# Powers of two for the weight chunks: bounds from products of their own bits on TensorE instead of sums and maxima

## The diff under test

The bound of a chunk is now made on TensorE. `chunk_bound` takes the upper 16 bits of each float32 weight, once read as bfloat16 and once as float16, and multiplies the two, 128 columns by 128 columns, summing 32 such products in one PSUM area; VectorE takes the diagonal (`chunk_diagonal`), TensorE spreads it by a product with ones, and `power_above` turns the sum's bits into those of a power of two. The gains g are bounded separately, once (`gains_top`, `gains_bound`). `chunk_sum`, `out_sum`, `chunk_top` and `chunk_rows` go. In body 0 the bound of chunk c + 1 stands ahead of project(c), its spread within project(c), VectorE makes the next factor between the low halves (`low_and_factor`), and the memory's transposes and products come after project(2) and project(3). In body 1 the bounds of both output chunks come after project(0), and the high and low halves of output chunk 6 come earlier on ScalarE and VectorE. The row spreads of the first two tiles use another PSUM bank.

```diff
+BOUND_SLOPE = 8.0 / 9
+BOUND_BASE = 13.6 * 2 ** 23
+LEAST = 1e-30
...
-            def chunk_sum(c):
-
-                st = STAGE[c]
-                act.wait_ge(stage_loaded[st], 16 * STAGE[:c + 1].count(st))
-                if c:
-                    act.wait_ge(w_sum, c)
-                if c > 1:
-                    act.wait_ge(w_top, c - 1)
-                n_rest = (KD - KT) * GC
-                act.activation(sum_waste[:, 0:n_rest], stage[st][:, KT:, :].rearrange("p k n -> p (k n)"), ACT.Abs,
-                               accum_out=row_max[:, c % 2, KT:KT + 1]).then_inc(w_sum, 1)
...
-            def out_sum(c, parts=range(3)):
-
-                loaded = 16 * STAGE[:c].count(STAGE[c])
-                act.wait_ge(stage_loaded[STAGE[c]], loaded + (16 if c == 6 else 32))
-                if c == 6:
-                    act.wait_ge(w_lo, highs(4))
-                for i, ks in enumerate((slice(0, 4), slice(4, 6), slice(6, KD))):
-                    if i not in parts:
-                        continue
-                    if c == 7 and i:
-                        have(act, s["x_sq"], 2)
-                    act.wait_ge(w_sum, 6 + OUT_SUMS * (c - 6) + i)
-                    n_sum = (ks.stop - ks.start) * GC
-                    act.activation(wo_waste[:, 0:n_sum], staged_out(c, ks).rearrange("p k n -> p (k n)"), ACT.Abs,
-                                   accum_out=out_rows[:, c - 6, i:i + 1]).then_inc(w_sum, 1)
...
                 if first:
                     chunk_high(0)
-                    chunk_sum(1)
-                    chunk_sum(2)
+                    row_squares()
                     chunk_high(1)
-                    chunk_sum(3)
-                    row_squares()
                 def key_halo():
...
                 if early:
-                    out_sum(6)
                     key_halo()
+                    row_squares()
+                    chunk_high(6, 0)
...
                 if first:
+                    memory_rows()
                     chunk_high(3)
-                    memory_rows()
-                    chunk_sum(5)
                 if early:
                     act.wait_ge(fail_ones, 1)
                     sigmoids(1)
-                    out_sum(7, (0,))
-                    row_squares()
+                    chunk_high(6, 1)
                 if isinstance(n, int) and n == 2:
                     chunk_high(7, 0)
...
-                if isinstance(n, int) and n < 0:
-                    chunk_sum(0)
...
-            def chunk_top(c):
-
-                st = STAGE[c]
-                dve.wait_ge(stage_loaded[st], 16 * STAGE[:c + 1].count(st))
-                if c == 0:
-                    dve.wait_ge(const_loaded, 16)
-                    dve.tensor_copy(g_rows[:, 0:KT], g_in[:, 0:KT])
-                    w_next(dve.tensor_reduce(g_rows[:, KT:KT + 1], g_in[:, KT:], AX.X, ALU.max, apply_absolute_value=True))
-                w_next(dve.tensor_reduce(row_max[:, c % 2, 0:KT], stage[st][:, 0:KT, :], AX.X, ALU.max,
-                                         apply_absolute_value=True))
-
-            def chunk_rows(c):
-
-                rows = row_max[:, c % 2, :]
+            def gains_top():
+
+                dve.wait_ge(const_loaded, 16)
+                w_next(dve.tensor_reduce(g_max[:, :], g_in[:, :], AX.X, ALU.max, apply_absolute_value=True))
+                dve.wait_ge(ident_moved, 32)
+                dve.tensor_scalar(g_diag, ident[:, :], g_max[:, :], None, ALU.mult).then_inc(w_top, 1)
+
+            def gains_bound():
+
+                dve.wait_ge(w_wide, 1)
+                w_next(dve.tensor_reduce(g_max[:, :], HEADS[:, 0:P], AX.X, ALU.max))
+                w_next(dve.tensor_scalar(g_max[:, :], g_max[:, :], LEAST, None, ALU.max))
+                w_next(dve.tensor_scalar(g_max[:, :].bitcast(U32), g_max[:, :].bitcast(U32), EXPONENT, None, ALU.bitwise_and))
+                dve.tensor_scalar(g_un[:, :], g_max[:, :], 2.0, None, ALU.mult)
+                w_next(dve.reciprocal(g_top[:, :], g_max[:, :]))
+                w_next(dve.tensor_scalar(g_top[:, :], g_top[:, :], TOP / 2, None, ALU.mult))
+
+            def chunk_diagonal(c):
+
                 dve.wait_ge(w_sum, c + 1)
-                w_next(dve.tensor_tensor(rows, rows, g_rows[:, :], ALU.mult))
-                w_next(dve.tensor_reduce(w_max[:, :], rows, AX.X, ALU.max, apply_absolute_value=True))
                 if c:
-                    dve.wait_ge(w_wide, c)
-                dve.tensor_scalar(w_diag, ident[:, :], w_max[:, :], None, ALU.mult).then_inc(w_top, 1)
+                    dve.wait_ge(w_wide, c + 1)
+                dve.scalar_tensor_tensor(w_diag, SMALL[:, 0:P], LEAST, ident[:, :], ALU.add, ALU.mult).then_inc(w_top, 1)
+
+            def power_above(power, sums):
+
+                w_next(dve.tensor_scalar(power.bitcast(I32), sums.bitcast(I32), BOUND_SLOPE, BOUND_BASE, ALU.mult, ALU.add))
 
             def chunk_factor(c):
 
-                dve.wait_ge(w_wide, c + 1)
+                dve.wait_ge(w_wide, c + 2)
                 w_next(dve.tensor_reduce(w_top_row[:, :], HEADS[:, 0:P], AX.X, ALU.max))
-                w_next(dve.tensor_scalar(w_exp[:, :], w_top_row[:, :], 1e-30, None, ALU.max))
+                power_above(w_exp[:, :], w_top_row[:, :])
                 w_next(dve.tensor_scalar(w_exp[:, :].bitcast(U32), w_exp[:, :].bitcast(U32), EXPONENT, None, ALU.bitwise_and))
                 w_next(dve.reciprocal(w_inv[:, :], w_exp[:, :]))
                 at = ORDER[c]
                 undo = 1.0 / TOP / XTOP
                 if at == G_V:
                     undo /= VDOWN * WTOP
-                dve.tensor_scalar(unscale[:, at:at + 1], w_exp[:, :], undo, None, ALU.mult)
+                dve.tensor_scalar(unscale[:, at:at + 1], w_exp[:, :], g_un[:, :], undo, ALU.mult, ALU.mult)
                 if c >= 2:
                     dve.wait_ge(w_hi, highs(c - 2))
-                dve.tensor_scalar(g_scaled[:, c % 2, :], g_in[:, :], w_inv[:, :], TOP, ALU.mult, ALU.mult
+                dve.tensor_scalar(g_scaled[:, c % 2, :], g_in[:, :], w_inv[:, :], g_top[:, :], ALU.mult, ALU.mult
                                   ).then_inc(w_factor, 1)
 
-            def chunk_low(c, part=None):
+            def chunk_low(c, part=None, some=range(KD)):
 
                 dve.wait_ge(w_factor, min(c, 6) + 1)
                 for i, ks in enumerate(pieces(c)):
-                    if part not in (None, i):
+                    if part not in (None, i) or i not in some:
                         continue
                     dve.wait_ge(w_hi, highs(c) - len(pieces(c)) + i + 1)
                     factor = g_scaled[:, c % 2, i:i + 1] if c < 6 else out_factor[:, c - 6:c - 5]
                     dve.scalar_tensor_tensor(pair_of(c, 1, ks), staged(c, ks), factor, pair_of(c, 0, ks),
                                              ALU.mult, ALU.subtract).then_inc(w_lo, 1)
 
-            def out_rows_top():
-
-                dve.wait_ge(w_sum, 6 + OC * OUT_SUMS)
-                w_next(dve.tensor_reduce(gain_top[:, :], out_rows[:, :, :], AX.X, ALU.max))
+            def out_diagonals():
+
+                dve.wait_ge(w_sum, 6 + OC)
                 for c in range(OC):
-                    last = dve.tensor_scalar(out_diag[:, c, :], ident[:, :], gain_top[:, c:c + 1], None, ALU.mult)
+                    last = dve.scalar_tensor_tensor(out_diag[:, c, :], SCORE[0][:, c * P:(c + 1) * P], LEAST, ident[:, :],
+                                                    ALU.add, ALU.mult)
...
+                def low_and_factor(c):
+
+                    chunk_low(c, some=range(0, 3))
+                    chunk_diagonal(c + 1)
+                    chunk_low(c, some=range(3, 6))
+                    chunk_factor(c + 1)
+                    chunk_low(c, some=range(6, KD))
+
                 if first:
-                    chunk_low(0)
-                    chunk_top(1)
-                    chunk_rows(1)
-                    next_factor(1)
-                    memory_turned(0)
-                    chunk_low(1)
-                    next_factor(2)
...
                 if first:
-                    chunk_low(2)
-                    memory_turned(1)
-                    next_factor(3)
+                    low_and_factor(2)
                 if early:
                     memory_values_split()
+                    out_diagonals()
                     memory_keys_turned()
+                    out_chunk_factors()
                     convolution(1)
...
                     if isinstance(n, int) and n < 0:
-                        chunk_rows(0)
+                        gains_bound()
+                        chunk_diagonal(0)
+                        chunk_factor(0)
                     if spreads(n + 1):
                         scale_rows()
-                    if isinstance(n, int) and n < 0:
-                        chunk_factor(0)
                     rows_low()
-                if early:
-                    chunk_low(6, 0)
                 if third:
```

(148 more changed lines are left out.)

25 lines of the change are left out of this document (4 added, 21 removed).

## The program it belongs to

```python
D_MODEL, SEQ, HEAD_DIM = 1024, 4096, 64      # one layer, 256 memory tokens, batch 1
def hybrid_layer(x, mem, norm_g, w_in, ..., w_mem_kv, w_out):
    h = rmsnorm(x, norm_g)
    proj = h @ w_in                           # w_in 1024 x 3072: six chunks of 512 columns
    sb_q, sb_k, sb_v, sb_gate, lru_x, lru_gate, xa_q, xa_gate = split(proj)
    q, k = rmsnorm per head of sb_q, sb_k
    sb_out = stick_breaking_attention(q, k, sb_v)          # 8 heads x 64, causal
    xc = causal_depthwise_conv(lru_x, conv_w, conv_b)      # width 4
    lru_out = rg_lru(xc, w_rg, b_rg, w_ig, b_ig, lambda)   # 4 blocks x 64, scan over time
    xa_out = memory_cross_attention(xa_q, mem, mem_g, w_mem_kv, ...)   # 4 heads x 64
    y = concat([sb_out * silu(sb_gate), lru_out * silu(lru_gate), xa_out * silu(xa_gate)])
    return x + y @ w_out                      # w_out 1024 x 1024: two chunks of 512 columns
```

## Where the time went without the edit

| | |
|---|---|
| time, median of 3 runs | 1538.61 us (1537.68 to 1539.49) |
| the profiled execution, time and span | 1536.46 us, span 1534.7 us |
| granted TensorE clock, mean | 0.992 |
| busy share of the span | TensorE 97%, VectorE 69%, ScalarE 61%, GpSimd 20% |
| first projection product of body 0 starts | 19.51 us |
| last projection product of body 0 starts | 77.40 us |
| TensorE products of the loop's kind, start to start at full clock | 0.216 us (float16, 512 columns), 0.43 us (float32, 512 columns) |

### Profiler output for the unedited kernel

How to read it: one execution, slowest core, us unless ns; L and a number is a source line. 1 busy time by engine, 2 the same in 40 slices (tenths; PEclk the granted TensorE clock), 3 DMA queues, 4 the chain that set the end, 5 groups by cost and what they waited for, 6 DMA issues and landing times.

```text
span 1534.7 us, 31219 instructions
## 1 busy us (share of the span) xinstructions
PE 1484.5 (97%) x11404; PEld 720.4 (47%) x11404; DVE 1051.4 (69%) x1907; ACT 935.3 (61%) x1721; POOL 309.1 (20%) x305
## 2 busy tenths in 40 slices
PE   4989999999999999999999999999999999999987
PEld 2444444444444444444444444444444444444443
DVE  6989766676666676666667666667666666766683
ACT  6888555665555676555566555567655557655570
POOL 3122112222211222111222221122221122212120
PEclk9999999999999999999999999999999999999998
DMA  9445646545645645554654564564555465456444
GB/s 364 194 133 109 152 105 144 121 118 136 147 108 125 141 115 123 140 135 104 144 120 116 136 146 110 125 140 114 123 142 133 105 145 120 116 135 147 107 103 125
DMA packets 443337, 205.84 MB, mean 134 GB/s; under 512 B 412000, under 2 KB 412448, under 8 KB 442144
## 3 DMA queue, kind: packets, MB, share of 16 engines
q1 hardware_dynamic: 443008, 205.18, 55.1%
q10 hardware_dynamic: 288, 0.13, 0.0%
HBM read 55.53 MB, written 50.53 MB: 69 GB/s over the span
## 4 chain that ended last, share of the span: by engine, by line
PE 87%; DVE 3%; DMA 3%; ACT 3%; SPq 2%; issue 1%; ACTq 0%; DVEq 0%
PE bank L1850 26%; PE bank L1852 26%; PE bank L1851 26%; DMA wo_pair<-in_w_in 2%; SPq L507 2%; PE bank L2057 2%; PE bank L1898 2%; PE bank L1922 1%; PE bank L1949 1%; PE bank L1940 1%; PE bank L1993 0%; PE bank L1834 0%; PE bank L1988 0%; PE bank L1990 0%; PE bank L1989 0%
## 5 line engine op out<-in xcount | busy, mean ns | idle before, releaser
L1850 PE MATMUL bank<-w_pair,x_hi 128*128 128x512 f16 x1528 | 581.2, 380 | 10.5 <-DVE w_pair L1274 4.6
L1851 PE MATMUL bank<-w_pair,x_hi 128*128 128x512 f16 x1528 | 580.3, 380 | 0.0
L1852 PE MATMUL bank<-w_pair,x_lo 128*128 128x512 f16 x1528 | 580.1, 380 | 0.0
L1013 ACT ACTIVATE q_raw<-bank,unscale 128x512 f32<-128x512 f32 x32 | 22.0, 687 | 375.0 <-PE bank L1852 372.5
L1850 PEld LDWEIGHTS bank<-w_pair,x_hi 128*128 128x128 f16 x1528 | 149.6, 98 | 189.8 <-issue 11.8
L1852 PEld LDWEIGHTS bank<-w_pair,x_lo 128*128 128x128 f16 x1528 | 149.8, 98 | 181.3 <-issue 1.7
L1851 PEld LDWEIGHTS bank<-w_pair,x_hi 128*128 128x128 f16 x1528 | 149.8, 98 | 169.7 <-issue 2.1
L1850 PE MATMUL bank<-wo_pair,y_hi 128*128 128x512 f16 x480 | 181.9, 379 | 0.6 <-issue 0.6
L1851 PE MATMUL bank<-wo_pair,y_hi 128*128 128x512 f16 x480 | 181.9, 379 | 0.0
L1852 PE MATMUL bank<-wo_pair,y_lo 128*128 128x512 f16 x480 | 181.9, 379 | 0.0
L764 POOL TENSOR_TENSOR fail_and_take<-fail_and_take,seen 128x512 f32<-128x512 f32 x32 | 40.6, 1269 | 689.0 <-ACT fail_and_take L916 689.0
(11 more groups left out here) (271 smaller groups left out, 2438.2 us busy)
## 6 DMA issues: line engine op xcount, KB each, us to landing
xy<-in_x SPq DMA_DIRECT2D x32, 512.0 KB, 4.6
spare<-in_x SPq DMA_DIRECT2D x31, 512.0 KB, 4.2
out<-spare SPq DMA_DIRECT2D x30, 512.0 KB, 2.9
gate_kept<-gate SPq DMA_DIRECT2D x32, 256.0 KB, 2.2
v_kept<-v_sb SPq DMA_DIRECT2D x32, 256.0 KB, 2.1
fail_and_take<-v_sb SPq DMA_DIRECT2D x64, 128.0 KB, 2.4
q_kept<-q_t SPq DMA_DIRECT2D x32, 256.0 KB, 4.0
k_kept<-k_t SPq DMA_DIRECT2D x32, 256.0 KB, 4.4
```

Of the source, the lines that this page charges most:

```text
L1850: pe.matmul(dst, hi[:, k, :], pair[:, 0, k, :], start=k == 0, stop=False)
L1851: pe.matmul(dst, hi[:, k, :], pair[:, 1, k, :], start=False, stop=False)
L1852: last = pe.matmul(dst, lo[:, k, :], pair[:, 0, k, :], start=False, stop=k == KD - 1)
```

## On the chip

Slower: a run takes 1.2% more time than it did.

The changed kernel takes 1556.47 us (median of 4 runs, 1554.57 to 1558.74) against 1538.76 us before: 17.7 us more, ratio 1.0121 with a 95% interval of 1.0107 to 1.0134. Its profiled execution took 1556.6 us with a span of 1554.8 us and a mean granted clock of 0.989.

What follows compares the result with a forecast made beforehand. TensorE sets the time; only its gaps in the first 165 us matter. Body 0 recovers about 9 us against 9 of bounds, 1 lost at start; body 1 about 6 against 3.6: 1 to 2 us less, 1537.0 us, range 1529 to 1546.

Steps and rivals of the forecast that it cites:

- 15 us of relief: TensorE's gaps closing as ScalarE and VectorE lose sums and maxima: about 9 us in body 0, about 6 in body 1.
- the order, put at 1 us: Body 0's start: the second chunk's bound now stands ahead of the first projection; 1 us counted as lost.
- the price of the products: TensorE's stream: seven bounds of 1.8 us stand in it, 12.6 us added; the first runs in idle time.
- The price of a bound: On TensorE, 32 products at half a float32 transpose's 0.11 us each: 1.8 us per bound.
- way to the slower side: Weight loads of 100 ns pace TensorE's small products: 3.2 us a bound, 22 for seven, 1547 us; slower overall 0.33.
- The cost in TensorE's stream: Seven bounds standing in TensorE's stream over bodies 0 and 1 add 12.6 us.
- About 9 us recovered: Body 0: of some 11 us idle or half-clock TensorE, about 9 us come back, against 9 us of bounds.
- 1 us at the start: Ahead of the first projection: the second chunk's bound costs 1 to 2 us there, counted as 1 us lost.
- About 6 us recovered: Body 1: high halves leave ScalarE 4 to 5 us earlier, gaps and low clock nearly vanish; about 6 us, against 3.6 added.

## Afterwards

### Why the prediction was wrong

Forecast were 1537.0 us with a range to 1546; measured were 1556.47. The main cause of the 17.7 us is the new order of the first two bodies (a body is the work of one tile, the first two carry the weights' conversion): it puts the conversion of the weight chunks, the first rows and ScalarE's evictions behind TensorE's bounds, behind the memory's products and behind a late factor. Changed in three places, with every product kept, the time falls to 1547.02 us: 9.5 us of the 17.7. With two of the three changed and 31 of 32 products left out it is still 1550.40 us, 12.1 over the kernel before. The products and the relief alone, each added to the kernel before, come to at most 10.6 us more and to 5.7 us less, 4.9 us together; that leaves about 12.8 us to the order, if the parts add up. They do so only roughly: with three quarters of the products left out of the changed kernel, its time fell by 3.8 us and its span by 6.7. No run has both without the new order, and some 3 us of the order's share are not traced to a place.

The forecast missed by 19.5 us. In its own terms, 15 us of relief, 9 in body 0 and 6 in body 1, were worth 5.7, which is 9.3 us of the miss, and the order, put at 1 us, cost about 12.8, which is 11.8; the price of the products, put at 12.6, was up to 2 us too high.

Point by point:

- **The price of a bound held at full clock and missed at the start.** It was put at 1.8 us from a float32 transpose; the trace shows 1.85 us at full clock. The two first ones ran at the pace of half clock, 3.4 us each, after 13.5 and 4.6 us in which TensorE had stood idle. The Trainium skill (TensorE: Matmul & The Clock Gate, section Back-to-back issue gap) gives about 56 ns for a single product of 128 columns and about 81 ns in a sustained stream with weight loads. By the latter an estimate of the bound is 2.6 us; the trace shows 58 ns per product with a weight load for each, so here the shorter figure holds. The forecast's way to the slower side, a pace of 100 ns by the weight load's row, did not happen; the kernel got slower by another road.
- **The cost in TensorE's stream was of the right size, for the old order.** Forecast were 12.6 us for seven bounds in the stream; the products of all eight, added to the kernel before, made it 10.6 us slower, with some waits that the added products brought of their own. In the new order their removal gives little or nothing: with the rows and the output pieces put back, 1550.40 us with 32 products per bound and 1550.40 us with one. TensorE then waited where the products had stood, and its granted clock was 0.83 and not 1.00 at 50 to 60 and at 90 to 100 us.
- **"About 9 us recovered" in body 0 failed: this step was mis-sized.** The gaps and half-clock stretches of TensorE in body 0 were counted, about 11 us, and nearly all of them laid to the sums and maxima. Cutting these to a sliver in the kernel before gave 5.7 us in all, of which 3.6 us in body 0 (55.9 us from its first product to that of body 1, before 59.5). The waits for the spread of a bound fell from 3.7 to 0.7 us there; what stayed are 2.0 us for the memory's load, about 3 us of pace at half clock, and small waits. In the changed kernel body 0 did not shrink but grew, from 59.5 to 62.6 us: VectorE stood still for 13.5 us and ScalarE for 14.3 us behind the last chunk's bound, which waited in TensorE's queue for 13.7 us of memory products, though its chunk had been loaded (the DMA share is 0.00 to 0.01 from 60 to 80 us). With that bound and its spread put among the memory products the time fell by 3.4 us, 1.6 us of it by the start of body 1 and 1.7 us as TensorE kept full clock later.
- **"1 us at the start" failed.** It was 7.7 us. The prediction saw that the second bound stands ahead of project(0), and not that the first tile's scaling had moved behind the first bound and factor (20.27 us, before 15.15), nor that both bounds would run at half clock (with three quarters of their products left out, project(0) starts 4.5 us earlier too). With the rows' work first, project(0) starts at 22.5 us and not at 27.2, and the time falls by 2.8 us.
- **"About 6 us recovered" in body 1 failed.** The gaps it counted, 3.5 and 1.8 us and a clock of 0.83 at 110 to 130 us, lie behind the first head product (108.67 us). With the sums of the kernel before cut to a sliver, 1.3 us came back there; in the changed kernel nothing did, from that product to the start of body 2 it takes 13.9 us, before 13.5. Ahead of it the change lost: up to its head products body 1 grew from 29.7 to 38.0 us. The prediction took the sums off ScalarE and did not follow what was put in their place: the row squares, which wait for a load (6.4 us; it was issued 11.8 us later than before, body 1 itself starting 10.8 us later), and the first high half of output chunk 6, whose factor VectorE makes only after the memory's keys are turned, stood ahead of the key eviction and the sigmoids. Moving only the squares gave 0.8 us, as the factor's wait (6.67 us) took their place; moving both gave body 1 3 us back. Nor was there anything to recover in this stretch: with the sums cut to a sliver it stays 29.7 us.

### What to carry to other kernels

Work moved to the engine that sets the end can cost most of its time there or nothing: the same products cost up to 10.6 us in the old order, and nothing measurable in one in which that engine waited anyway. The relief of the helpers is worth only the part of the gaps that their work ended last: cutting the helper's work to a sliver in the old kernel measures this before anything is rebuilt. When an operation that starts a conversion moves into a queue that runs in order, look at what stands ahead of it there: here a small one behind 13.7 us of independent work let two other engines stand still. And when one wait at the head of a queue is taken away, look for the next one behind it before a gain is expected.

### What the runs showed of the hardware

A product of 128 columns by 128, with a weight load of its own and 16-bit values read at every second position, starts every 58 ns at full clock, and every 105 to 107 ns at half clock; a float32 transpose of the same size starts every 109 ns at full clock. No run has the same products from operands that lie side by side, so what the distance in memory costs is not measured; a float16 product of 512 columns starts every 216 ns, 54 ns for each 128 columns. The clock of the same work followed what TensorE had done just before: the second bound took 3.4 us after 4.6 us of idle time (granted clock 0.66 at 20 to 30 us), and 1.85 us when it started 1.5 us after the end of the first, with a spread between them (1.00). The granted clock of 10 to 20 us reads 1.00 in both, though the first bound, after 13.5 and 14.0 us without work, had the pace of half clock: there the record does not show what the pace does.
